# A third buffer for the second tile's weights, taken from the ring of gather slots

## Chip, cores and metric

The kernel runs on one core of a Trainium2 chip. The metric is device time in microseconds (us), the median of several executions; one more execution was profiled. Five engines work side by side, each through its own list of instructions: TensorE (PE; PEld is its weight load), VectorE (DVE), ScalarE (ACT), GpSimd (POOL) and SyncE (SP), which here only issues transfers. They tell each other of finished work by semaphores. Transfers between HBM and the on-chip memory run on 16 DMA engines that all issuers share.

## What is computed

Two transformer blocks in a row, on 256 positions of width 1024 in float32. The change touches the second block alone: an attention half, and then a feed-forward half that looks up experts in a table (PEER). Cut to what matters, for all 256 positions:

```python
proj = h @ w_in[l]                                   # 1024 x 2496, then two attentions
x = x + gate1 * (mixed @ w_out[l])                   # 1024 x 1024
h2 = rms_norm(x, g_ffn[l]) * (1.0 + scale2) + shift2
q = (h2 @ w_q).reshape(-1, 8, 128)                   # 1024 x 1024; 8 heads
# ... s1, s2: scores against two sets of 128 keys; best 16 pairs of each head -> expert, g
act = gelu(einsum('cd,chkd->chk', h2, u[expert]))    # 8 * 16 = 128 experts per position
out = einsum('chk,chkd->cd', g * act, v[expert])     # u, v: 16384 x 1024 each
x = x + gate2 * out
```

## The kernel before

The 256 positions are two tiles, 0 and 1, of 128 rows, one row per partition. The second block is staged so that tile 1's attention runs beside tile 0's look-up of experts, and tile 1's own look-up comes last.

**Gathers.** The tables u and v stand side by side as `peer_uv`, 8 KB a row. Gather n (n from 0 to 255: tile n // 128, expert n % 128) fetches one row for each of the 128 positions, 1 MB in all, by an indirect DMA that POOL issues (L2431). The gather's slot, 8 KB in each partition, is then used by four engines in turn: VectorE takes the dot product of the first half with the position's activations (L2244), ScalarE applies gelu (L1439), POOL multiplies the result into a diagonal matrix (`expert_diagonal`, L2403), and TensorE multiplies this diagonal with the second half of the slot and adds it up in PSUM (L1036, four matmul rows per gather; called the sum of gather n here, signalled by `pe_used`). Only then is the slot free.

**The ring of slots.** `slot_table` deals out the slots in turn: `SLOTS` to begin with, and at the gathers named in `JOIN` further ones that have come free by then. Before: 7 slots at first (`first_slot`, and six halves of the weight buffers `wr0` to `wr2`), an eighth in `xc` at gather 7, three more at gather 88 in the memory of tile 1's finished attention, and at gather 118 the two in which tile 1's weights had been. Thus eight slots serve gathers 7 to 87, eleven 88 to 117, and thirteen the rest. In the loop over n at the end of POOL's program, POOL first lays the diagonals up to `before + LEAD` (LEAD = 2), where `before` is the gather that had the slot last, then waits for the sum of `before`, and then issues. So a gather stands behind both waits, and all later gathers and diagonals stand behind it.

**Tile 1's weights.** Tile 1's projections read their weights in 18 pieces (two of 880 KB, sixteen of 1024 KB): `tok` 2, `qb` 2, `kb` 2, `qa` 2, `vb` 2, `wout` 4, `wpq` 4. Before, two buffers in the arena hold them by turns. SP issues pieces 0 and 1 early (L526) and piece j later, when piece j-2 has been used (L534; `PIECE_DONE` lists the signal for each). TensorE takes them between its sums in an order written out by hand: `until(tick)` does the sums up to tick - 2 and then the next bit of tile 1's work follows (L861, L888, L870, L1186 and L1007 are the matmuls that read pieces). VectorE and ScalarE have such lists too, with dot products and gelus up to a tick.

**Where tile 1's attention ends.** At tick 77 TensorE has done the sums to 74 and transposes tile 1's normalized mix (L852), which VectorE normalizes (L2077) only after dot product 79. The product with `w_out` (L1186) then runs in pieces between the sums from 75 on.

Of the kernel before, what the change touches and what calls it, by code (L numbers as in the profile page):

```python
# [14 lines left out]
P = 128  # L15
S = 256
NT = S // P
D = 1024
KT = D // P
# [7 lines left out]
SLOTS, DIAGS, LAG, LEAD = 7, 8, 2, 2  # L27
# [155 lines left out]
JOIN = {SLOTS: 1, 88: 3, 118: 2}  # L183
# [99 lines left out]
def program(nc, A, out):  # L283
    ctx = ExitStack()
    with ctx:
# [21 lines left out]
        first_slot = sb("first_slot", [P, 2 * D])  # L307
# [68 lines left out]
        piece = [region(50 + 8 * i, KT * 256) for i in range(2)]  # L376
# [40 lines left out]
        p_in = [sem(f"p_in{i}") for i in range(2)]  # L417
# [11 lines left out]
        gring = [wr[(wpq0 + i // 2 - 1) % NS][:, (i % 2) * 2 * D:(i % 2 + 1) * 2 * D] for i in range(SLOTS - 1)]  # L429
        gring = [first_slot[:, :]] + gring  # L430
        gring += [xc[:, 0:2 * D]] + [region(kb0, 2 * D) for kb0 in (8, 19, 70, 50, 58)]

        def piece_at(j):
            n = PIECE_FROM[j][2]
            return piece[j % 2][:, 0:KT * n].rearrange("p (k n) -> p k n", k=KT)

        def piece_land(j):
            return piece[j % 2][:, 0:KT * PIECE_FROM[j][2]]
# [23 lines left out]
        def _(sp):  # L462
# [18 lines left out]
            for i, (name, src, k, cols, _, _) in enumerate(blocks):  # L481
# [32 lines left out]
                if name == "tok":  # L514
# [10 lines left out]
                    for j in range(2):  # L525
                        sp.dma_start(piece_land(j), pieces[j]).then_inc(p_in[j % 2], 16)  # L526
# [4 lines left out]
            for j in range(2, len(pieces)):  # L531
                signal, count = PIECE_DONE[j - 2]
                sp.wait_ge(s[signal], count)
                sp.dma_start(piece_land(j), pieces[j]).then_inc(p_in[j % 2], 16)  # L534
# [12 lines left out]
        def _(pe):  # L547
# [295 lines left out]
            def landed_piece(j):  # L843
                pe.wait_ge(p_in[j % 2], 16 * (j // 2 + 1))
                return piece_at(j)
# [1509 lines left out]
        def _(pool):  # L2355
# [51 lines left out]
            for n in range(SETS):  # L2407
# [5 lines left out]
                if n == 1:  # L2413
                    pool.wait_ge(s["wout_ready"], 2)
                elif n == 3:
                    pool.wait_ge(s["pair_ready"], filled("pq01"))
                elif n == 5:
                    pool.wait_ge(s["pair_ready"], filled("pq03"))
                elif n == SLOTS:
                    pool.wait_ge(s["h2_done"], 1)  # L2420
                elif n in JOIN:
                    if JOIN[n] == 3:
                        pool.wait_ge(s["pv_ready"], 2 * UNITS)
                        pool.wait_ge(s["oss_done"], 4)
                    else:
                        pool.wait_ge(s["pair_ready"], filled("ks13b"))
# [31 lines left out]
```

## Time and profile before

| what | us |
|---|---|
| median of 3 runs | 1464.35 |
| lowest and highest run | 1464.03, 1465.04 |
| the profiled execution | 1460.45 |
| its span, first to last instruction | 1458.4 |
| TensorE busy / VectorE busy | 1330.5 / 860.1 |
| POOL busy / ScalarE busy | 430.8 / 284.8 |
| all indirect gathers in it | 256, from 762.5 us on |

Read it by stages: TensorE's 91% is an average over a first block that multiplies large matrices, and a last stage in which it has less to do. In the last stage, from the first gather on, the DMA engines are the busy ones. The profile's span starts with the first instruction; 2.05 us of the profiled execution lie outside it.

### The profile page before, as it was taken

Reading aid. Unit: us, or ns where it says so; the run is one execution under the profiler, and the core shown is the slowest. Engines: PE = TensorE matmul, PEld = TensorE weight load, DVE = VectorE, ACT = ScalarE, POOL = GpSimd, SP = SyncE. Lnnn points to the kernel's source line nnn. Section 1 sums busy time; section 2 is a strip of 40 time slices with the busy share of each in tenths; the row PEclk is TensorE's granted clock in tenths of the full one; section 3 lists DMA queues with packets and bytes.
Section 4 is the critical chain, followed back from the end, with each engine's and each line's share of the span. In section 5 each row is a group of like instructions: output and inputs, shape, how many; then the busy total and the mean of one; then the engine's idle time right before and its main releaser. Section 6 shows DMA issues by size and latency. Waiting matters only on the chain.

```text
span 1458.4 us, 14811 instructions
## 1 busy us (share of the span) xinstructions
PE 1330.5 (91%) x5269; PEld 863.7 (59%) x5269; DVE 860.1 (59%) x2028; ACT 284.8 (20%) x680; POOL 430.8 (30%) x547
## 2 busy tenths in 40 slices
PE   7999999999999999999998999988998777777786
PEld 6887888898868777767566644445552222222222
DVE  3558461236117888844357668775666677766654
ACT  2123101032010000013423124531221112111101
POOL 0002000120001000000005445664556555655551
PEclk9999999999999999999899999998999999999999
DMA  8343533311366888767339999998999999999995
GB/s 284 118 173 116 218 130 115 116 59 58 128 231 241 290 291 297 267 216 289 116 124 420 423 424 422 422 417 353 425 425 426 425 426 425 426 425 426 426 425 250
DMA packets 119369, 426.10 MB, mean 292 GB/s; under 512 B 10674, under 2 KB 34680, under 8 KB 84224
## 3 DMA queue, kind: packets, MB, share of 16 engines
q0 software_dynamic: 37072, 270.59, 44.4%
q1 hardware_dynamic: 82224, 154.57, 29.5%
q8 instruction: 42, 0.69, 0.2%
q14 instruction: 31, 0.25, 0.0%
HBM read 424.05 MB, written 1.08 MB: 292 GB/s over the span
## 4 chain that ended last, share of the span: by engine, by line
PE 61%; DMA 29%; ACT 3%; DVE 3%; issue 2%; POOL 2%; SPq 0%; POOLq 0%; DVEq 0%; ACTq 0%
PE psum L563 30%; DMA wr<-peer_uv,arena 13%; DMA arena<-peer_uv,arena 8%; PE psum L1036 7%; DMA xc<-peer_uv,arena 4%; PE psum L811 4%; DMA first_slot<-peer_uv,arena 3%; PE psum L888 2%; PE psum L787 2%; PE psum L861 1%; PE psum L608 1%; PE psum L1186 1%; POOL arena L2403 1%; PE psum L1054 1%; PE psum L1007 1%
## 5 line engine op out<-in xcount | busy, mean ns | idle before, releaser
L563 PE MATMUL psum<-hT,wr 128*128 128x256 f32 x1792 | 389.8, 379 | 1.6 <-DVE hT L1592 1.6
L563 PEld LDWEIGHTS psum<-hT,wr 128*128 128x128 f32 x1792 | 339.8, 190 | 50.8 <-issue 5.3
L1036 PE MATMUL psum<-wr,arena 128*128 128x512 f32 x576 | 279.3, 615 | 39.5 <-POOL arena L2403 39.3
L2244 DVE CUSTOM_DVE_ANT_0 wr<-psum,wr 128x1024 f32<-128x1024 f32 x144 | 176.1, 1223 | 118.2 <-DMA wr<-peer_uv,arena 117.6
L1036 PEld LDWEIGHTS psum<-wr,arena 128*128 128x128 f32 x576 | 102.9, 193 | 180.8 <-issue 179.9
L2403 POOL TENSOR_SCALAR arena<-cst,arena 128x128 f32<-128x128 f32 x256 | 121.9, 476 | 193.5 <-ACT arena L1439 187.7
L2431 POOL DMA_INDIRECT wr<-peer_uv,arena x144 | 143.9, 999 | 75.0 <-PE psum L1036 47.4
L1036 PE MATMUL psum<-arena 128*128 128x512 f32 x256 | 125.8, 616 | 33.6 <-POOL arena L2403 33.6
L1439 ACT ACTIVATE arena<-arena 128x1 f32<-128x1 f32 x256 | 50.9, 202 | 504.3 <-DVE arena L2244 503.9
L2244 DVE CUSTOM_DVE_ANT_0 arena<-psum,arena 128x1024 f32<-128x1024 f32 x64 | 78.4, 1224 | 55.1 <-DMA arena<-peer_uv,arena 55.1
L1036 PEld LDWEIGHTS psum<-arena 128*128 128x128 f32 x256 | 44.0, 190 | 111.4 <-issue 111.2
L2386 POOL TENSOR_TENSOR arena<-arena 128x512 f32<-128x512 f32 x11 | 16.9, 1536 | 217.4 <-DVE arena L1607 217.4
L1887 DVE SCALAR_TENSOR_TENSOR arena<-arena,csil 128x512 f32<-128x512 f32 x96 | 79.2, 825 | 3.0
L1605 DVE TENSOR_SCALAR arena<-psum,vec 128x256 f32<-128x256 f32 x68 | 29.7, 479 | 86.4 <-PE psum L563 78.5
L1607 DVE SCALAR_TENSOR_TENSOR arena<-psum,vec,arena 128x255 f32<-128x255 f32 (+1 forms) x160 | 69.8, 477 | 2.8
L2431 POOL DMA_INDIRECT arena<-peer_uv,arena x64 | 64.2, 1003 | 15.7 <-issue 12.4
L2374 POOL TENSOR_TENSOR arena<-arena,xc 128x512 f32<-128x512 f32 x12 | 17.0, 1445 | 167.6 <-PE psum L710 133.7
L2431 POOL DMA_INDIRECT first_slot<-peer_uv,arena x24 | 24.0, 1000 | 129.7 <-DVE arena L2192 116.5
L811 PE MATMUL psum<-wr,arena 128*128 128x512 f32 x128 | 55.6, 592 | 0.0
L563 PE MATMUL psum<-arena,wr 128*128 128x256 f32 x256 | 55.4, 379 | 0.0
L1036 PE MATMUL psum<-first_slot,arena 128*128 128x512 f32 x96 | 47.7, 621 | 7.1 <-POOL arena L2403 7.1
L563 PEld LDWEIGHTS psum<-arena,wr 128*128 128x128 f32 x256 | 48.6, 190 | 7.0 <-issue 0.5
(332 smaller groups left out, 1548.4 us busy)
## 6 DMA issues: line engine op xcount, KB each, us to landing
wr<-in_w_in SPq DMA_DIRECT2D x22, 2048.0 KB, 8.3
arena<-in_w_ada SPq DMA_DIRECT2D x12, 2048.0 KB, 9.7
wr<-in_w_up SPq DMA_DIRECT2D x22, 1024.0 KB, 7.8
arena<-piece SPq DMA_DIRECT2D x16, 1024.0 KB, 9.0
wr<-in_w_down SPq DMA_DIRECT2D x5, 2048.0 KB, 9.5
wr<-in_w_a_out SPq DMA_DIRECT2D x2, 2048.0 KB, 8.0
wr<-in_w_b_out SPq DMA_DIRECT2D x2, 2048.0 KB, 8.4
wr<-in_w_o SPq DMA_DIRECT2D x2, 2048.0 KB, 7.7
```

What stands on the lines that cost most here:

```text
L563: mm = nc.tensor.matmul(bank[p % 4][:, f * S:(f + 1) * S], slot(i)[:, k, c:c + P], act[:, k, :], start=k == 0, stop=k == KT - 1)
L787: mm = nc.tensor.matmul(bank[4 + 2 * n + t][:, :], sgb[:, k, t * P:(t + 1) * P], slot(23 + n)[:, k, :], start=k == 0, stop=k == KT - 1)
L811: mm = nc.tensor.matmul(bank[4 + 2 * n + t][:, :], act_ffn[:, f, t * P:(t + 1) * P], slot(i)[:, row, n * BANK:(n + 1) * BANK], start=f == ...
L888: mm = nc.tensor.matmul(o[:, f * P:(f + 1) * P], w[:, k, f * P:(f + 1) * P], hT[:, k, tiles_of[t]], start=k == 0, stop=k == KT - 1)
L1036: mm = nc.tensor.matmul(bank[(6, 0)[t] + half][:, :], diag[:, n % DIAGS, :], gring[slot_of][:, D + half * BANK:D + (half + 1) * BANK], sta ...
L1439: A_(col, dots[:, t, c:c + 1], ACT.Gelu).then_inc(s["gelu_done"], 1)
L1605: ins = V.tensor_scalar(dst[:, n, :], src[:, n, :], w, None, ALU.mult)
L1607: ins = V.scalar_tensor_tensor(out=dst[:, n, back:S], in0=src[:, n, 0:S - back], scalar=w, in1=dst[:, n, back:S], op0=ALU.mult, op1=ALU.add)
L1887: ins = V.scalar_tensor_tensor(out=part, in0=ada[j % 2][:, k, :], scalar=csil[:, k:k + 1], in1=part, op0=ALU.mult, op1=ALU.add)
L2244: V.tensor_tensor_reduce(gring[slot_of][:, 0:D], h2[t], gring[slot_of][:, 0:D], 1.0, 0.0, ALU.mult, ALU.add, dots[:, t, c:c + 1]).then_inc ...
L2403: G.tensor_scalar(diag[:, n % DIAGS, :], ident, wgt[:, t, c:c + 1], gsoft[:, t, c:c + 1], ALU.mult, ALU.mult).then_inc(s["diag_done"], 1)
L2431: G.indirect_dma_start(gring[slot_of], None, A["peer_uv"], bass.IndirectOffsetOnAxis(ap=eid[:, t, c:c + 1], axis=0)).then_inc(g_in[slot_of ...
```

## The change

One slot of the ring, `first_slot`, becomes `third_piece`, a third buffer for pieces. `SLOTS` goes from 7 to 6, so the slot in `xc` joins at gather 6 and seven slots serve gathers 6 to 87, ten 88 to 117. At gather 118 three slots join, this buffer among them, and thirteen serve the rest as before. SP issues pieces 0 to 2 early, and piece j when piece j-3 has been used. POOL's waits for the weight buffers move down by one gather, since the ring now begins with them. The wait at gather 118 is now the one that is written for a count of 3.

```diff
-SLOTS, DIAGS, LAG, LEAD = 7, 8, 2, 2
+SLOTS, DIAGS, LAG, LEAD = 6, 8, 2, 2
...
-JOIN = {SLOTS: 1, 88: 3, 118: 2}
+JOIN = {SLOTS: 1, 88: 3, 118: 3}
...
-        first_slot = sb("first_slot", [P, 2 * D])
+        third_piece = sb("third_piece", [P, KT * 256])
...
-        piece = [region(50 + 8 * i, KT * 256) for i in range(2)]
+        piece = [region(50, KT * 256), region(58, KT * 256), third_piece[:, :]]
...
-        gring = [wr[(wpq0 + i // 2 - 1) % NS][:, (i % 2) * 2 * D:(i % 2 + 1) * 2 * D] for i in range(SLOTS - 1)]
-        gring = [first_slot[:, :]] + gring
-        gring += [xc[:, 0:2 * D]] + [region(kb0, 2 * D) for kb0 in (8, 19, 70, 50, 58)]
+        gring = [wr[(wpq0 + i // 2 - 1) % NS][:, (i % 2) * 2 * D:(i % 2 + 1) * 2 * D] for i in range(SLOTS)]
+        gring += [xc[:, 0:2 * D]] + [region(kb0, 2 * D) for kb0 in (8, 19, 70, 50, 58)] + [third_piece[:, :]]
...
-            return piece[j % 2][:, 0:KT * n].rearrange("p (k n) -> p k n", k=KT)
+            return piece[j % 3][:, 0:KT * n].rearrange("p (k n) -> p k n", k=KT)
...
-            for j in range(2, len(pieces)):
-                signal, count = PIECE_DONE[j - 2]
+            for j in range(3, len(pieces)):
+                signal, count = PIECE_DONE[j - 3]
                 sp.wait_ge(s[signal], count)
-                sp.dma_start(piece_land(j), pieces[j]).then_inc(p_in[j % 2], 16)
+                sp.dma_start(piece_land(j), pieces[j]).then_inc(p_in[j % 3], 16)
...
-                pe.wait_ge(p_in[j % 2], 16 * (j // 2 + 1))
+                pe.wait_ge(p_in[j % 3], 16 * (j // 3 + 1))
...
-                if n == 1:
+                if n == 0:
                     pool.wait_ge(s["wout_ready"], 2)
-                elif n == 3:
+                elif n == 2:
                     pool.wait_ge(s["pair_ready"], filled("pq01"))
-                elif n == 5:
+                elif n == 4:
                     pool.wait_ge(s["pair_ready"], filled("pq03"))
```

What this does to the order of instructions, at three places. First SP, from the early pieces on, before; rows with "waits" name the semaphores that SP waits for first:

```order
L526 DMA arena<-piece0 128x1760 [waits ada_used]
L526 DMA arena<-piece1 128x1760
L497 DMA wr1<-in_w_in_2 128x8x512 [waits down_ready]
L497 DMA wr2<-in_w_in_2 128x8x512 [waits down_ready]
L497 DMA wr0<-in_w_in_2 128x8x512 [waits pair_ready]
L497 DMA wr1<-in_w_in_2 128x8x512 [waits pair_ready]
L497 DMA wr2<-in_w_out_2 128x8x512 [waits pair_ready]
L497 DMA wr0<-in_w_out_2 128x8x512 [waits pair_ready]
L497 DMA wr1<-in_w_peer_q_2 128x8x512 [waits pair_ready]
L497 DMA wr2<-in_w_peer_q_2 128x8x512 [waits wout_ready]
L534 DMA arena<-piece2 128x2048 [waits piece_used]
L534 DMA arena<-piece3 128x2048 [waits pair_ready]
```

And the same stretch of SP now, with the new buffer under its name:

```order
L525 DMA arena<-piece0 128x1760 [waits ada_used]
L525 DMA arena<-piece1 128x1760
L525 DMA third_piece<-piece2 128x2048
L496 DMA wr1<-in_w_in_2 128x8x512 [waits down_ready]
L496 DMA wr2<-in_w_in_2 128x8x512 [waits down_ready]
L496 DMA wr0<-in_w_in_2 128x8x512 [waits pair_ready]
L496 DMA wr1<-in_w_in_2 128x8x512 [waits pair_ready]
L496 DMA wr2<-in_w_out_2 128x8x512 [waits pair_ready]
L496 DMA wr0<-in_w_out_2 128x8x512 [waits pair_ready]
L496 DMA wr1<-in_w_peer_q_2 128x8x512 [waits pair_ready]
L496 DMA wr2<-in_w_peer_q_2 128x8x512 [waits wout_ready]
L533 DMA arena<-piece3 128x2048 [waits piece_used]
```

Piece 2 has moved ahead of eight loads of weights, and piece 3 stands behind the wait that piece 2 had.

Second, POOL where the gathers begin, before (gathers 0 to 8; L2403 is a diagonal):

```order
L2431 DMA first_slot<-peer_uv,arena 128x2048 [waits eid_done]
L2431 DMA wr0<-peer_uv,arena 128x2048 [waits wout_ready]
L2431 DMA wr0<-peer_uv,arena 128x2048
L2431 DMA wr1<-peer_uv,arena 128x2048 [waits pair_ready]
L2431 DMA wr1<-peer_uv,arena 128x2048
L2431 DMA wr2<-peer_uv,arena 128x2048 [waits pair_ready]
L2431 DMA wr2<-peer_uv,arena 128x2048
L2431 DMA xc<-peer_uv,arena 128x2048 [waits h2_done]
L2403 TENSOR_SCALAR arena<-cst,arena 128x128 [waits gelu_done,norm_done]
L2403 TENSOR_SCALAR arena<-cst,arena 128x128 [waits gelu_done] x2
L2431 DMA first_slot<-peer_uv,arena 128x2048 [waits pe_used]
```

And POOL there now (gathers 0 to 7):

```order
L2430 DMA wr0<-peer_uv,arena 128x2048 [waits eid_done,wout_ready]
L2430 DMA wr0<-peer_uv,arena 128x2048
L2430 DMA wr1<-peer_uv,arena 128x2048 [waits pair_ready]
L2430 DMA wr1<-peer_uv,arena 128x2048
L2430 DMA wr2<-peer_uv,arena 128x2048 [waits pair_ready]
L2430 DMA wr2<-peer_uv,arena 128x2048
L2430 DMA xc<-peer_uv,arena 128x2048 [waits h2_done]
L2402 TENSOR_SCALAR arena<-cst,arena 128x128 [waits gelu_done,norm_done]
L2402 TENSOR_SCALAR arena<-cst,arena 128x128 [waits gelu_done] x2
L2430 DMA wr0<-peer_uv,arena 128x2048 [waits pe_used]
```

Seven gathers instead of eight stand ahead of the first diagonals, and the first gather that waits for a sum is number 7 instead of 8.

Third, POOL where three slots join at gather 88 (the three rows of arena slots, one of them standing for two), with gathers 86 and 87 ahead of them, before:

```order
L2431 DMA wr2<-peer_uv,arena 128x2048 [waits pe_used]
L2403 TENSOR_SCALAR arena<-cst,arena 128x128 [waits gelu_done,pe_used]
L2431 DMA xc<-peer_uv,arena 128x2048 [waits pe_used]
L2431 DMA arena<-peer_uv,arena 128x2048 [waits oss_done,pv_ready]
L2431 DMA arena<-peer_uv,arena 128x2048 x2
L2403 TENSOR_SCALAR arena<-cst,arena 128x128 [waits gelu_done,pe_used]
L2431 DMA first_slot<-peer_uv,arena 128x2048 [waits pe_used]
```

And POOL there now:

```order
L2430 DMA wr1<-peer_uv,arena 128x2048 [waits pe_used]
L2402 TENSOR_SCALAR arena<-cst,arena 128x128 [waits gelu_done,pe_used]
L2430 DMA wr1<-peer_uv,arena 128x2048 [waits pe_used]
L2430 DMA arena<-peer_uv,arena 128x2048 [waits oss_done,pv_ready]
L2430 DMA arena<-peer_uv,arena 128x2048 x2
L2402 TENSOR_SCALAR arena<-cst,arena 128x128 [waits gelu_done,pe_used]
L2430 DMA wr2<-peer_uv,arena 128x2048 [waits pe_used]
```

Gather 87 has moved from the slot in `xc`, last held by gather 79, to one last held by gather 80; the three that join stand right behind it in both.

## Rows read from the trace of the kernel before

**Rows 1.** The page's slices: rate of all DMA, 40 equal parts of the span

```profile
GB/s 284 118 173 116 218 130 115 116 59 58 128 231 241 290 291 297 267 216 289 116 124 420 423 424 422 422 417 353 425 425 426 425 426 425 426 425 426 426 425 250
```

**Rows 2.** Table of stretches: busy time of each engine, clock, DMA share and rate

```profile
core 0: us, PE busy (x) PEld busy (x) DVE busy (x) ACT busy (x) POOL busy (x), PEclk, DMA share, GB/s
650.00:657.00 7.00, 5.55 (x20) 2.73 (x19) 3.71 (x8) 2.95 (x7) 0.00 (x0) 1.00 0.73 313
657.00:660.00 3.00, 3.00 (x9) 1.41 (x8) 1.29 (x2) 0.03 (x1) 0.00 (x0) 1.00 0.13 11
868.00:990.00 122.00, 108.89 (x333) 52.68 (x332) 96.74 (x281) 55.85 (x126) 69.22 (x94) 0.95 1.01 421
990.00:1000.00 10.00, 10.00 (x28) 5.96 (x28) 6.54 (x15) 0.61 (x3) 2.90 (x4) 0.78 0.56 185
1000.00:1067.00 67.00, 64.18 (x261) 38.94 (x260) 40.00 (x104) 16.70 (x39) 37.86 (x49) 1.00 1.00 421
1067.00:1445.00 378.00, 300.84 (x663) 109.76 (x662) 250.87 (x628) 58.63 (x186) 216.11 (x296) 1.00 1.00 422
```

**Rows 3.** Chain that ended last, 960 to 1000 us: start, us, what

```profile
974.59 12.59 DMA xc<-peer_uv,arena
...
988.54 0.50 DVE xc L2077
...
989.08 1.12 PE psum L852 x4
```

**Rows 4.** Timeline of POOL: start, us, instruction, [idle before it, ended by]

```profile
977.14 1.00 POOL L2431 DMA_INDIRECT first_slot<-peer_uv,arena  x1 [0.26 <-issue]
...
982.06 1.00 POOL L2431 DMA_INDIRECT wr<-peer_uv,arena  x1 [0.20 <-issue]
...
993.89 1.00 POOL L2431 DMA_INDIRECT wr<-peer_uv,arena  x1 [7.51 <-PE psum L1036]
...
997.83 1.00 POOL L2431 DMA_INDIRECT wr<-peer_uv,arena  x1 [2.46 <-PE psum L1036]
...
1007.74 0.94 POOL L2431 DMA_INDIRECT arena<-peer_uv,arena  x1 [0.30 <-issue]
```

**Rows 5.** Timeline of VectorE: the first dot product behind the hole

```profile
999.66 1.23 DVE L2244 CUSTOM_DVE_ANT_0 wr<-psum,wr 128x1024 f32<-128x1024 f32 x1 [3.22 <-DMA wr<-peer_uv,arena]
```

**Rows 6.** SP's issues of pieces: ns each, first and last start; timeline row for 744.93

```profile
L526 SPq DMA_DIRECT2D arena<-piece x2: 433/939/1445, 643.1 to 644.6; - x2
744.93 3.31 SPq L534 DMA_DIRECT2D arena<-piece  x2
L534 SPq DMA_DIRECT2D arena<-piece x8: 327/328/328, 786.8 to 856.0; - x8
L534 SPq DMA_DIRECT2D arena<-piece x6: 327/328/328, 999.3 to 1055.5; - x6
```

**Rows 7.** Groups from 800 us on: busy, mean ns | idle before, ended by

```profile
L1007 PE MATMUL psum<-hT,arena 128*128 128x128 f32 x128 | 15.8, 276 | 1.8 <-ACT arena L1351 1.8
...
L1186 PE MATMUL psum<-arena,hT 128*128 128x256 f32 x64 | 15.7, 389 | 0.0
L870 PE MATMUL psum<-arena,hT 128*128 128x256 f32 x64 | 15.1, 379 | 0.0
```

**Rows 8.** POOL's gathers issued from 868 to 982 us, 46 of them

```profile
DMA to landing us min/median/max: 8.4/10.7/12.6
```

**Rows 9.** The same for the one gather issued at 993.89 us

```profile
DMA to landing us min/median/max: 5.7/5.7/5.7
```

**Rows 10.** POOL issues of gathers 43 and 68; VectorE's dot products 42 and 67

```profile
887.82 1.00 POOL L2431 DMA_INDIRECT wr<-peer_uv,arena  x1 [0.20 <-issue]
894.39 1.22 DVE L2244 CUSTOM_DVE_ANT_0 wr<-psum,wr 128x1024 f32<-128x1024 f32 x1
950.53 1.00 POOL L2431 DMA_INDIRECT wr<-peer_uv,arena  x1 [0.20 <-ACT arena L1439]
956.46 1.23 DVE L2244 CUSTOM_DVE_ANT_0 wr<-psum,wr 128x1024 f32<-128x1024 f32 x1 [0.46 <-DMA wr<-peer_uv,arena]
```

**Rows 11.** Timeline of TensorE: the sum of gather 80

```profile
1007.72 1.88 PE L1036 MATMUL psum<-first_slot,arena 128*128 128x512 f32 x4
```

**Rows 12.** POOL's gathers issued from 1007 to 1085 us, from gather 87 on

```profile
DMA to landing us min/median/max: 9.1/20.2/25.4
```

More of the change, by code:

```diff
@@ L416, in program @@
         g_in = [sem(f"g_in{i}") for i in range(SLOTS + sum(JOIN.values()))]
-        p_in = [sem(f"p_in{i}") for i in range(2)]
+        p_in = [sem(f"p_in{i}") for i in range(3)]
         bank_free = [sem(f"bank_free{i}") for i in range(4)]
@@ L428, in program @@
         wpq0 = next(i for i, b in enumerate(blocks) if b[0] == "wpq")
-        gring = [wr[(wpq0 + i // 2 - 1) % NS][:, (i % 2) * 2 * D:(i % 2 + 1) * 2 * D] for i in range(SLOTS - 1)]
-        gring = [first_slot[:, :]] + gring
-        gring += [xc[:, 0:2 * D]] + [region(kb0, 2 * D) for kb0 in (8, 19, 70, 50, 58)]
+        gring = [wr[(wpq0 + i // 2 - 1) % NS][:, (i % 2) * 2 * D:(i % 2 + 1) * 2 * D] for i in range(SLOTS)]
+        gring += [xc[:, 0:2 * D]] + [region(kb0, 2 * D) for kb0 in (8, 19, 70, 50, 58)] + [third_piece[:, :]]
         def piece_at(j):
             n = PIECE_FROM[j][2]
-            return piece[j % 2][:, 0:KT * n].rearrange("p (k n) -> p k n", k=KT)
+            return piece[j % 3][:, 0:KT * n].rearrange("p (k n) -> p k n", k=KT)
         def piece_land(j):
-            return piece[j % 2][:, 0:KT * PIECE_FROM[j][2]]
+            return piece[j % 3][:, 0:KT * PIECE_FROM[j][2]]
         def filled(name):
@@ L524, in _ @@
                     sp.wait_ge(s["ada_used"], 12)
-                    for j in range(2):
-                        sp.dma_start(piece_land(j), pieces[j]).then_inc(p_in[j % 2], 16)
+                    for j in range(3):
+                        sp.dma_start(piece_land(j), pieces[j]).then_inc(p_in[j % 3], 16)
                 if name == "wo" and blocks[i - 1][0] == "wo":
@@ L529, in _ @@
                     sp.dma_start(nfg, A["norm_final_g"].partition_broadcast(P)).then_inc(s["row_in"], 16)
-            for j in range(2, len(pieces)):
-                signal, count = PIECE_DONE[j - 2]
+            for j in range(3, len(pieces)):
+                signal, count = PIECE_DONE[j - 3]
                 sp.wait_ge(s[signal], count)
-                sp.dma_start(piece_land(j), pieces[j]).then_inc(p_in[j % 2], 16)
+                sp.dma_start(piece_land(j), pieces[j]).then_inc(p_in[j % 3], 16)
             sp.wait_ge(s["eid_done"], H)
```

## Prediction

> **What bounds the kernel now.** I read the page's slices first: from the 22nd of the 40 slices to the last but one the GB/s stand between 417 and 426, with one exception, the 28th at 353 [rows 1]. The table of stretches says the same with the DMA engines' share: 1.01 over 868 to 990 us, 1.00 from 1000 us on, but 0.56 and 185 GB/s from 990 to 1000 us [rows 2]. So the last 680 us are a stream of gathers of 1 MB each at some 421 GB/s, and nothing else decides the end: the time is the moment at which the stream starts again after that one hole, plus the bytes still to come divided by the rate. A buffer, a wait or an earlier load matters only if it changes the length of a gap in this stream, or the bytes on either side of the hole.
>
> Whose hole is it? Numbering helps: until gather 87 the slot xc holds gathers 7, 15, ..., 79, 87, so the xc gather that lands at 974.59 + 12.59 = 987.18 us is gather 79. VectorE takes its dot product, then normalizes, and only at 989.08 us can TensorE transpose [rows 3]; TensorE stood before that transpose, in its own order, with the sum of gather 75 behind it. POOL sees this as follows: gather 82 goes out at 982.06, then POOL idles 7.51 us for TensorE, and gather 83 goes out at 993.89, because with eight slots it takes the slot of gather 75 [rows 4]. All that was issued by then has been moved, and the next data, gather 83's, is used at 999.66 [rows 5].
>
> **The ring gets one slot shorter.** Gather n now takes the slot of gather n-7 instead of n-8 up to 87, and the diagonals that POOL lays ahead of a gather move by one too. The start of POOL's order, shown with the change, makes it plain: behind the first three diagonals stands gather 7 where gather 8 stood. Every wait that POOL passes is therefore the same wait, passed at the same moment, with a gather that is one lower in number: gather n goes out when gather n+1 went out. At the hole this means that the issue at 993.89 is gather 82's. One more gather stands behind the hole. Its price is 1,048,576 bytes at 421 GB/s [rows 2], 2.49 us. **Term 1: +2.49 us.**
>
> **The pieces of weights shift by one as well.** A piece is 1024 KB, the size of a gather, and costs the stream the same 2.49 us when it moves while the stream is full. With three buffers, piece j waits for what piece j-1 waited for, so pieces go out at the same moments with numbers one higher, and one more goes out at the very start. Before: 2 at 643.1 and 644.6, 2 from 744.93, 8 from 786.8 to 856.0, 6 from 999.3 to 1055.5 [rows 6]. After: 3, 2, 8 and 5. Between the stream's start and the hole there are 8 in both; behind the hole there is one less. **Term 2: -2.49 us.** The extra early piece has room: the engines move 11 GB/s from 657 to 660 us [rows 2].
>
> Does an earlier piece help TensorE directly? The three groups of matmuls that read pieces, L870, L1186 and L1007, show idle time of 0.0, 0.0 and 1.8 us, and the 1.8 is ended by ScalarE, none by a piece [rows 7]. So nothing is gained there: 0.
>
> **The moment of restart stays.** It hangs on gather 79's landing, and in front of it the stream carries the same 80 gathers and 8 pieces. Gather 79 itself goes out a place later, when gather 80 went out, at 977.14 [rows 4]; it is in the queue 10 us before its landing at 987.18.
>
> **Whether seven slots keep the stream full** is the one cost that this trace doesn't show. I call the time from issue to landing the lead. From 868 to 982 us it was 8.4 at least and 10.7 in the median, with the stream full [rows 8]; gather 83, issued into an empty queue, needed 5.7 [rows 9]. The new lead of gather n is its old landing less the old issue of n+1. For gather 67 that is 956.46 - 950.53 = 5.9, for 42 it is 894.39 - 887.82 = 6.6 [rows 10]; over all 78 gathers from 4 to 81 these are the two shortest, and none is under 5.7. A gather that has 5.7 loses nothing, so the cost is 0 from this side. From the other side, 8.4 is the least that was seen to keep the stream full: then an ordinary turn of the ring slips by what 42 lacks, 8.4 - 6.6 = 1.8, and the turn with 67 by 2.5; for the five turns from gather 40 to 74 that is 4 x 1.8 + 2.5 = 9.7 us. Below nothing there is nothing: a gather that goes out later can't land earlier. Between 0 and 9.7 I take 0.1, near the 5.7, since that row measures what a gather needs from issue to landing, while 8.4 is only what happened to be there. **Term 3: +0.1.**
>
> By the Trainium skill ("DMA: Bandwidth & Descriptors", on the anatomy of a DMA from GpSimd) a DMA takes about 2.0 us plus its bytes at 436 GB/s, an estimate of 4.4 us for 1 MB. The trace shows 5.7 for it, and the measurement decides; by 4.4 the shortest lead would have 1.5 us to spare instead of 0.2, and term 3 would be 0.
>
> **After the hole** three slots join at gather 88 in both. In POOL's order, shown with the change, a gather of the ring, 87, stands right ahead of them. It now waits for the sum of gather 80, which ends at 1007.72 + 1.88 = 1009.60 [rows 11], where before the first joining gather went out at 1007.74 [rows 4]: 2.1 us later. The leads from here on run from 9.1 to a median of 20.2 [rows 12], so 2.1 us, and the one slot that is missing until 118, are covered. At 118 the piece buffers join all three together, the ring has 13 slots as before, and the end of the stream is as before: 0. If that cover were gone, each turn would slip by up to 2.49.
>
> **The sum.** 2.49 - 2.49 + 0.1 on the profiled execution, 1460.45 us: 1460.55. That execution is 3.9 us under the median of the runs, 1464.35; the same distance above gives **1464.5 us**.
>
> **The rivals.**
> First, slower: seven slots don't hold the stream. The place is gathers 40 to 74, where the leads become short. It decides from a needed lead of about 7.0 us on: then 4 x 0.4 + 1.1 = 2.7 us are lost, about 0.2%, and at 8.4 the 9.7 us above: 1467 to 1474, some 1470 in the middle. For it speaks that no gather in a full stream was seen with less than 8.4; against it speak the 5.7 of gather 83. Under "Perfetto Trace Analysis", on optimization strategy, the Trainium skill says that consistent bubbles on the engine that should be saturated can mean too few buffers; taking a buffer from the saturated stream is what would cause them. Rows 2 show none at eight slots. 0.12.
>
> Second, the early piece isn't free: it goes out just ahead of SP's next load of weights, and if that load starts later, TensorE's chain slips by up to the 2.49 us that term 2 gave back: 1467.0. Against it: 650 to 657 us has a share of 0.73 and 657 to 660 of 0.13 [rows 2], that is 1.9 + 2.6 = 4.5 us of free time for 2.5. 0.08.
>
> Third, the piece is given back but the hole takes no toll: gather 82 would have to slip into the slack of the restart, where issues are 4 us apart (993.89 to 997.83 [rows 4]) and the engines are not full. Then 1462.0. Against it: the issues of the restart are tied to TensorE's sums, one gather each. 0.06.
>
> **How the numbers follow.** The forecast has 0.74. A measurement of this kernel can tell about 0.2%, 2.9 us. The forecast, the second rival and most of the third lie within it: 0.82 same. The first gives 0.14 slower with a little of the second; 0.04 is left for faster. For 8 in 10 the range takes the forecast, its runs' spread of about 1 us, the second rival and a needed lead a little above what I take: 1463.0 to 1467.2.
>
> **What would show it.** In the new profile the hole should start some 2.5 us earlier and end at the same moment, about 994; eight pieces should go out between 786 and 856 and five behind the hole; the least lead before the hole should be near 5.9 with the share still 1.01 from 868 to 987. If the share there is under 0.98, or the landing of gather 79 comes after 988, the first rival is at work; if the stream's first gather goes out later than before, the second.

## The result, and the profile after

The change made the kernel slower, by about 5 us: 1469.03 us in the median (1464.39 to 1474.49) against 1464.05 (1460.51 to 1465.24) for the kernel before in the same session, a ratio of 1.003 with a 95% interval of 1.002 to 1.004. The prediction was 1464.5 us, within 1463.0 to 1467.2, with 0.82 for no difference. The first rival, a ring too shallow for the stream, is what happened. The profiled execution of after took 1468.97 us, its span 1466.4, so it stands for the median well. That of before, 1460.45, was one of the quickest of its kind; this will matter.

The page's slices of the kernel after, rate of all DMA, to be held against [rows 1]:

```profile
GB/s 282 117 173 115 213 132 115 115 59 58 132 227 250 293 292 295 247 243 288 115 157 397 423 422 406 420 374 342 425 425 424 425 425 426 425 426 425 424 425 243
```

In [rows 1] one slice stood out, the 28th. Here the 25th has 406 and the 27th 374 as well: the stream loses bytes well ahead of the hole. The table of stretches of after says the same (its columns are those of [rows 2]: busy time of each engine, granted clock, DMA share, GB/s):

```profile
650.00:657.00 7.00, 5.55 (x20) 2.81 (x19) 2.76 (x6) 3.53 (x8) 0.00 (x0) 1.00 1.03 434
657.00:660.00 3.00, 3.00 (x9) 1.32 (x8) 0.97 (x4) 0.67 (x2) 0.00 (x0) 1.00 0.52 213
868.00:990.00 122.00, 113.34 (x332) 54.14 (x332) 93.68 (x271) 51.52 (x117) 67.89 (x94) 0.94 1.00 402
990.00:1000.00 10.00, 3.57 (x8) 2.01 (x9) 6.56 (x17) 4.32 (x10) 0.82 (x2) 0.57 0.80 334
1000.00:1010.00 10.00, 10.00 (x31) 6.04 (x30) 3.87 (x11) 0.61 (x3) 4.35 (x6) 0.92 0.62 213
1067.00:1445.00 378.00, 304.38 (x701) 115.49 (x700) 251.60 (x638) 62.21 (x192) 220.17 (x300) 0.99 1.01 425
```

From 868 to 990 us 402 GB/s stand where [rows 2] had 421. Over 122 us this is 2.3 MB, some 5.5 us of the stream: about what the change lost in the median, while the spans of the two profiled executions lie 8.0 us apart. The share of busy DMA engines is 1.00 all the same. The extra piece found its room at 650 to 660 us, and behind 1067 us the rate is the old one or a little above.

Where it was lost is seen in VectorE's dot products, since a dot product starts soon after its gather has landed (for gathers 35 to 79 of before within 0.7 us; the trace of after holds no landing times of its gathers). The table gives the start of some of them, in us of each trace's span, and the differences. It takes in the traces of the experiments below, so that one table serves for all. "Eight" and "seven" say which ring the gathers up to 81 had; run 7 had seven to gather 39 and run 8 from gather 40 on.

```
trace                    gather 0     41      66      74     104 |  0-41  41-66  66-74  74-104
before            eight    768.34  891.88  953.99  974.79 1070.58 | 123.5   62.1   20.8    95.8
12 before again   eight    768.70  892.91  955.73  976.94 1071.34 | 124.2   62.8   21.2    94.4
2  tight 82-87    eight    767.72  894.34  956.32  977.08 1074.62 | 126.6   62.0   20.8    97.5
4  late turn      eight    771.55  896.43  962.31  982.26 1074.10 | 124.9   65.9   20.0    91.8
7  tight 7-39     7/8      770.08  899.41  961.48  982.56 1076.69 | 129.3   62.1   21.1    94.1
8  tight 40-81    8/7      772.10  896.51  961.82  983.12 1077.87 | 124.4   65.3   21.3    94.8
1  tight 7-81     seven    769.72  901.03  965.94  989.90 1085.13 | 131.3   64.9   24.0    95.2
3  ring only      seven    772.33  896.98  960.98  982.32 1080.14 | 124.6   64.0   21.3    97.8
6  late turn+ring seven    769.54  896.30  961.66  982.37 1074.22 | 126.8   65.4   20.7    91.9
after             seven    769.43  894.68  958.15  982.11 1077.46 | 125.2   63.5   24.0    95.4
```

In after, 0 to 41 takes 1.7 us more than in before, 41 to 66 takes 1.4 more, 66 to 74 takes 3.2 more, and 74 to 104, with the hole in it, takes 0.4 less. The prediction's two terms of 2.49 stand in the last column and cancel; what it called 0.1 stands in the three before. Single traces scatter by several us. In each of these three stretches five traces have one ring and five the other; the medians with seven slots are longer by 2.4, 2.8 and 0.5 us.

Two places in after show how it goes. First gathers 41 to 43. POOL's issues and the diagonal ahead of gather 42, from its timeline (start, us, instruction, idle before it and what ended that):

```profile
886.95 1.01 POOL L2430 DMA_INDIRECT xc<-peer_uv,arena  x1 [1.73 <-PE psum L1035]
...
889.79 0.45 POOL L2402 TENSOR_SCALAR arena<-cst,arena 128x128 f32<-128x128 f32 x1 [1.83 <-ACT arena L1438]
890.44 1.00 POOL L2430 DMA_INDIRECT wr<-peer_uv,arena  x1 [0.20 <-issue]
...
892.10 1.00 POOL L2430 DMA_INDIRECT wr<-peer_uv,arena  x1 [0.18 <-issue]
```

And the dot products of the same three, from VectorE's timeline:

```profile
894.68 1.23 DVE L2243 CUSTOM_DVE_ANT_0 xc<-psum,xc 128x1024 f32<-128x1024 f32 x1 [0.52 <-DMA xc<-peer_uv,arena]
897.18 1.22 DVE L2243 CUSTOM_DVE_ANT_0 wr<-psum,wr 128x1024 f32<-128x1024 f32 x1
900.72 1.23 DVE L2243 CUSTOM_DVE_ANT_0 wr<-psum,wr 128x1024 f32<-128x1024 f32 x1 [0.86 <-DMA wr<-peer_uv,arena]
```

Gather 42 is the one whose new lead the prediction gave as 6.6 us. It got 897.18 - 890.44 = 6.7 at most, and it is on time, 2.50 behind gather 41. What held it back wasn't a slot but the diagonal of gather 37, which POOL lays ahead of it (42 - 7 + LEAD) and which waited 1.83 us for a gelu of ScalarE. The one that is late is gather 43: 3.54 us behind 42 instead of 2.5. Its own 8.6 us look ample, but they are long because it is late. When 42 went out, at most 40 and 41 were still outstanding, by the starts of the dot products (39's at 890.07), and from 896 to 899 us the rate is 330 GB/s.

Second, gathers 62 to 70. TensorE's timeline in after:

```profile
954.59 3.75 PE L1035 MATMUL psum<-xc,arena 128*128 128x512 f32 x4 [3.24 <-POOL arena L2402]
958.27 2.07 PE L955 MATMUL psum<-arena 64*128 64x256 f32 x4
960.27 3.78 PE L1035 MATMUL psum<-wr,arena 128*128 128x512 f32 x4
```

These two sums take 3.75 and 3.78 us, twice the usual 1.88 [rows 11]. The stretches of after around them show the granted clock (third number from the end; 1.00 is 2.4 GHz, 0.50 is 1.2) and the rate:

```profile
943.00:954.00 11.00, 8.35 (x28) 4.12 (x28) 8.61 (x23) 7.03 (x15) 4.06 (x7) 0.99 1.01 422
954.00:964.00 10.00, 9.41 (x13) 3.90 (x14) 7.26 (x22) 0.61 (x3) 4.80 (x7) 0.50 0.97 354
964.00:976.00 12.00, 12.00 (x41) 6.25 (x40) 7.26 (x24) 8.32 (x16) 8.29 (x12) 1.00 0.94 343
```

And the same place in before:

```profile
939.00:950.00 11.00, 8.24 (x28) 4.01 (x27) 8.77 (x23) 7.03 (x15) 4.04 (x7) 1.00 1.01 424
950.00:954.00 4.00, 3.53 (x5) 1.30 (x6) 2.89 (x9) 0.41 (x2) 3.23 (x5) 0.57 1.01 418
954.00:960.00 6.00, 6.00 (x25) 3.65 (x26) 5.42 (x15) 2.78 (x6) 3.60 (x5) 1.00 1.00 403
```

In both, TensorE idled 3.24 us for a diagonal and then ran at the lower clock, 0.5 of full speed; in before for some 3.4 us, in after for 10. The diagonal, gather 62's, was late on POOL itself, which waited 4.98 us for its gelu. The first line is POOL's in before. The next two are POOL's in after, with gather 67 behind the diagonal. The last three are ScalarE's in after:

```profile
949.88 0.45 POOL L2403 TENSOR_SCALAR arena<-cst,arena 128x128 f32<-128x128 f32 x1 [4.98 <-ACT arena L1439]
...
954.00 0.45 POOL L2402 TENSOR_SCALAR arena<-cst,arena 128x128 f32<-128x128 f32 x1 [4.98 <-ACT arena L1438]
954.64 1.00 POOL L2430 DMA_INDIRECT wr<-peer_uv,arena  x1 [0.20 <-ACT arena L1438]
...
947.70 1.28 ACT L1395 ACT_TABLE_LOAD   x1
...
950.72 1.28 ACT L1412 ACT_TABLE_LOAD   x1
...
952.33 1.28 ACT L1438 ACT_TABLE_LOAD   x1
```

Between two gelus ScalarE does an exponential and a square root for tile 1's attention here, with a table load of 1.28 us ahead of each and another ahead of the next gelu. With eight slots gather 68 stands behind this diagonal, with seven gather 67; [rows 10] show it as the issue at 950.53. So both of the short leads that the prediction found are waits for a gelu. POOL's waits from 868 to 982 us in after (us in total, times, longest):

```profile
POOL arena L2402 <- ACT arena L1438: 23.6, 15, 5.0
POOL wr L2430 <- PE psum L1035: 16.7, 10, 4.2
```

The waits of diagonals for gelus are as long in before, 23.7 us in all; all waits for sums together grow from 16.6 to 23.0. With the sums late, POOL waits, here for gather 70 (first line), and from 964 to 976 us the rate is 343 GB/s. The other lines are the restart behind the hole, gathers 82 to 84, to be held against [rows 4]:

```profile
964.33 1.00 POOL L2430 DMA_INDIRECT wr<-peer_uv,arena  x1 [4.23 <-PE psum L1035]
...
1001.23 1.00 POOL L2430 DMA_INDIRECT wr<-peer_uv,arena  x1 [7.57 <-PE psum L1035]
...
1005.07 1.00 POOL L2430 DMA_INDIRECT xc<-peer_uv,arena  x1 [2.35 <-PE psum L1035]
...
1008.51 1.00 POOL L2430 DMA_INDIRECT wr<-peer_uv,arena  x1 [1.95 <-ACT arena L1438]
```

The restart is gather 82's, as predicted, after the same idle time (7.57 for 7.51), but at 1001.23 instead of 993.89: the hole has moved, not grown. SP's pieces went as predicted too, three early, eight between 786 and 860, five behind the hole (SP's timeline, then its issues by line with duration, first and last start):

```profile
644.44 1.62 SPq L525 DMA_DIRECT2D arena<-piece  x2
646.10 0.43 SPq L525 DMA_DIRECT2D third_piece<-piece  x1
```

```profile
L533 SPq DMA_DIRECT2D arena<-piece x5: 327/328/328, 798.6 to 859.1; - x5
L533 SPq DMA_DIRECT2D third_piece<-piece x3: 328/328/328, 789.9 to 850.5; - x3
...
L533 SPq DMA_DIRECT2D arena<-piece x3: 328/328/328, 1006.6 to 1032.4; - x3
L533 SPq DMA_DIRECT2D third_piece<-piece x2: 327/328/328, 1015.2 to 1051.5; - x2
```

### The profile page after: what moved, and what is told of

It reads as the page before. It is cut to its first block, busy times and chain, and to the rows that moved or that the text cites. A ratio compares the mean times of both kernels' runs of the same rounds, so it can differ in the third digit from the quotient of the medians.

```text
span 1466.4 us, 14813 instructions
## 1 busy us (share of the span) xinstructions
PE 1336.0 (91%) x5269; PEld 869.2 (59%) x5269; DVE 860.8 (59%) x2028; ACT 285.4 (19%) x680; POOL 430.3 (29%) x547
## 4 chain that ended last, share of the span: by engine, by line
PE 61%; DMA 28%; DVE 3%; ACT 3%; issue 2%; POOL 2%; SPq 0%; POOLq 0%; DVEq 0%; ACTq 0%
PE psum L562 30%; DMA wr<-peer_uv,arena 17%; PE psum L1035 7%; DMA arena<-peer_uv,arena 6%; DMA xc<-peer_uv,arena 4%; PE psum L810 4%; PE psum L887 2%; PE psum L786 2%; DMA third_piece<-peer_uv,arena 2%; PE psum L860 2%; PE psum L869 1%; PE psum L607 1%; PE psum L1185 1%; PE psum L1006 1%; PE psum L1053 1%
## 5 line engine op out<-in xcount | busy, mean ns | idle before, releaser
L1035 PE MATMUL psum<-wr,arena 128*128 128x512 f32 x624 | 305.1, 621 | 41.7 <-POOL arena L2402 41.6
L2243 DVE CUSTOM_DVE_ANT_0 wr<-psum,wr 128x1024 f32<-128x1024 f32 x156 | 190.8, 1223 | 134.6 <-DMA wr<-peer_uv,arena 134.5
L1035 PEld LDWEIGHTS psum<-wr,arena 128*128 128x128 f32 x624 | 114.2, 196 | 195.1 <-issue 193.7
L2430 POOL DMA_INDIRECT wr<-peer_uv,arena x156 | 157.2, 1008 | 216.3 <-DVE arena L2191 116.3
L1035 PE MATMUL psum<-xc,arena 128*128 128x512 f32 x100 | 49.8, 622 | 7.7 <-POOL arena L2402 7.7
L810 PE MATMUL psum<-wr,arena 128*128 128x512 f32 x128 | 55.6, 592 | 0.0
L1328 ACT ACTIVATE arena<-arena 128x512 f32<-128x512 f32 x11 | 6.9, 630 | 189.4 <-DVE arena L1606 189.4
```

The costliest lines, as they stand in the source:

```text
L810: mm = nc.tensor.matmul(bank[4 + 2 * n + t][:, :], act_ffn[:, f, t * P:(t + 1) * P], slot(i)[:, row, n * BANK:(n + 1) * BANK], start=f == ...
L1035: mm = nc.tensor.matmul(bank[(6, 0)[t] + half][:, :], diag[:, n % DIAGS, :], gring[slot_of][:, D + half * BANK:D + (half + 1) * BANK], sta ...
L2243: V.tensor_tensor_reduce(gring[slot_of][:, 0:D], h2[t], gring[slot_of][:, 0:D], 1.0, 0.0, ALU.mult, ALU.add, dots[:, t, c:c + 1]).then_inc ...
L2430: G.indirect_dma_start(gring[slot_of], None, A["peer_uv"], bass.IndirectOffsetOnAxis(ap=eid[:, t, c:c + 1], axis=0)).then_inc(g_in[slot_of ...
```

## The experiments

Theory A: the ring of seven is too shallow for the stream. Its rivals are the prediction on record (seven slots hold, the loss is elsewhere) and theory B (the third early piece causes it). All times of before below are from the sessions of the runs beside them: 1462.87 us in the median for runs 1 to 4, 1463.60 for 5 to 8, 1463.39 for 9 to 12. A loss or gain in us is the ratio's share of that median.

**Run 1: the waits of a seven-slot ring alone.** Nothing else of the change is made. The edit moves both waits that hang on `before`, the one for a sum and the one for diagonals.

```diff
                 slot_of, _, before = GATHER[n]
+                if 7 <= n < 82:
+                    before = n - 7
                 while before is not None and laid <= before + LEAD:
```

> The kernel before with its eight slots and two piece buffers, but POOL passes gathers 7 to 81 under the waits of a seven-slot ring (the sum of gather n-7, and the diagonals laid ahead to match). Buffers, pieces and everything from gather 82 on stay. Theory A (the ring of seven is too shallow): nearly all of the 5 us appear here, 1464 + 5 to 7 = 1469 to 1471 us, the landing of gather 79 slips by 5 to 7 us against before, and the rate from 868 to 987 us is near 403 GB/s instead of 421. The prediction on record (seven slots hold the stream): 1464.1 us, +0.1. Theory B (the third early piece and SP's order cost it): 0, since the pieces are untouched.

1470.39 us against 1462.87, ratio 1.0048 (1.0034 to 1.0062): 7.0 us, between 5.0 and 9.1. That is what theory A says; the prediction's 0.1 is out, and theory B explains none of this, since the pieces are as before. The stretches of this run:

```profile
868.00:990.00 122.00, 115.41 (x321) 54.54 (x322) 88.92 (x262) 50.78 (x114) 65.08 (x90) 0.90 0.98 381
960.00:971.00 11.00, 8.57 (x12) 3.68 (x13) 8.26 (x23) 2.34 (x7) 4.80 (x7) 0.58 0.94 349
```

381 GB/s is below the 403 expected, and the dot product of gather 79 starts 15.1 us later than in before (1002.33 against 987.20), not 5 to 7. The profiled execution was the longest of its runs (1476.06 us), and that of before one of the quickest. This execution too had a low clock at gather 63's sum, and 66 to 74 took 24.0 us as in after.

**Runs 7 and 8: the same, on either side of gather 40.** The edit is that of run 1 with `7 <= n < 40` and with `40 <= n < 82`.

> The kernel before, but only gathers 7 to 39 wait as in a seven-slot ring. If the loss goes by the leads in the trace of before (14 to 17 us there, but for the last few), 0 to 1 us: 1463 to 1464. If sums that TensorE delivers late in an execution count as much as the short leads, half of the 7 us of the whole stretch: 1466.

> The kernel before, but only gathers 40 to 81 wait as in a seven-slot ring; here stand the short leads. By the leads: nearly all of the 7 us, 1469 to 1470. If late sums count as much: half of it, 1466 to 1467. The prediction's 0.1: 1463.

Run 7: 1465.72 us, ratio 1.0017 (1.0004 to 1.0031), 2.5 us. Run 8: 1466.47 us, ratio 1.0014 (1.0002 to 1.0027), 2.0 us. So the loss isn't confined to gathers 40 to 74, where the prediction's rival had put it; the first half, whose leads in the trace of before are 15.9 us in the median (issues from 780 to 860 us), loses about as much. The two halves add to 4.5 us and run 1 lost 7.0; the intervals overlap widely, so where between 4.5 and 7 term 3 lies stays open.

**Run 2: term 1 alone.** The edit of run 1 with `82 <= n < 88`.

> The kernel before, but only gathers 82 to 87 wait as in a seven-slot ring: gather 82 now stands behind TensorE's transposes, where gather 83 was the first. Term 1 alone. The prediction's first step: one more gather behind the hole, +2.5 us, 1466.5. The third rival on record (the restart has slack): 0. Theory A says nothing of this stretch.

1466.25 us, ratio 1.0017 (1.0004 to 1.0030): 2.5 us, as expected. In the table 74 to 104 takes 97.5 us; the five traces that have the hole and the old order of both gathers and pieces around it (before, 12, 7, 8, 1) take 94.1 to 95.8, 94.9 on average. The third rival on record is out.

**Run 3: the changed ring, the old pieces.**

```diff
-            return piece[j % 3][:, 0:KT * n].rearrange("p (k n) -> p k n", k=KT)
+            return piece[j % 2][:, 0:KT * n].rearrange("p (k n) -> p k n", k=KT)
...
-                    for j in range(3):
+                    for j in range(2):
...
-            for j in range(3, len(pieces)):
-                signal, count = PIECE_DONE[j - 3]
+            for j in range(2, len(pieces)):
+                signal, count = PIECE_DONE[j - 2]
```

> The changed kernel, but its pieces use two buffers by turns as before, and the third buffer lies idle until gather 118: 2 early pieces, 2, 8, and 6 behind the hole. Theory A: the loss of the changed kernel stays and term 2 is no longer given back, so 2.5 us above the changed kernel, 1471.5. Theory B (the third early piece causes the loss): the loss of 5 us goes and only term 1 is left, 1464 + 2.6 = 1466.6. Had the third piece given nothing back, it would equal the changed kernel, 1469.

1470.02 us, ratio 1.0049 (1.0032 to 1.0065), 7.2 us above before, 2.2 more than the changed kernel's 5.0. Theory B is out: it expected 1466.6, and without the third early piece the loss isn't gone. Whether it is larger than the changed kernel's can't be told by the times, since the intervals overlap. The traces speak for it: 74 to 104 takes 97.8 us here and 97.5 in run 2, which also has one more gather behind the hole and the old pieces, but 95.4 in after. So the third buffer gives back about what term 2 said.

**Run 5: what a gather needs in a running stream.** The disputed number by itself.

```diff
+PHASES = ((1, 16), (2, 32), (3, 32), (4, 32), (5, 32))
...
+            for window, count in PHASES:
+                for j in range(count):
+                    if j >= window:
+                        landed(n - window)
...
+                    G.indirect_dma_start(ring[n % SLOTS][:, :], None, A["peer_uv"], ...)
```

> A kernel of gathers alone, 144 of 1 MB each with 8 KB rows at random indices as in the stream; everything else of the computation is left out and the output is a copy of the input. POOL issues gather n as soon as gather n-W has landed: 16 gathers with W = 1, then 32 each with W = 2, 3, 4 and 5. It measures the lead that a gather needs in a running stream. The prediction's 5.7 us: W = 1 some 6.0 us a gather, W = 2 some 3.0, and the full 2.49 from W = 3 on (a lead of 7.5). The other bound, 8.4 us: W = 3 still stays above, 8.4/3 = 2.8 us, and only W = 4 (a lead of 10) is full.

The stretches of this run, of which there is one execution, one within each W from 1 to 5 (only VectorE and POOL run here; the last two numbers are the DMA share and GB/s):

```profile
30.00:100.00 70.00, 0.00 (x0) 10.66 (x12) 1.00 0.50 178
115.00:200.00 85.00, 0.00 (x0) 26.21 (x28) 1.00 0.91 343
225.00:290.00 65.00, 0.00 (x0) 20.62 (x23) 1.00 0.96 358
320.00:376.00 56.00, 0.00 (x0) 21.02 (x23) 1.00 1.01 423
405.00:460.00 55.00, 0.00 (x0) 20.60 (x22) 1.00 1.01 423
```

And POOL's gathers in the same stretches for W = 1, 2 and 3, first and last issue and the time to landing (minimum, median, maximum):

```profile
L73 POOL DMA_INDIRECT slot<-peer_uv,eid x12: 936/936/938, 33.8 to 99.6; - x12
DMA to landing us min/median/max: 5.2/5.4/5.6
...
L73 POOL DMA_INDIRECT slot<-peer_uv,eid x28: 936/936/938, 115.8 to 197.7; - x28
DMA to landing us min/median/max: 5.2/5.3/5.7
...
L73 POOL DMA_INDIRECT slot<-peer_uv,eid x23: 936/936/938, 225.5 to 290.0; - x23
DMA to landing us min/median/max: 6.7/7.9/8.7
```

The table of DMA issues for W = 4 gives the median time to landing as its last number:

```profile
slot<-peer_uv,eid POOLq DMA_INDIRECT x28, 9.2
```

One gather every (99.6 - 33.8)/11 = 5.98 us with one outstanding, 3.03 with two, 2.93 with three, and 2.49 with four. The 5.7 us of [rows 9] are right for a gather that is alone. But three outstanding don't fill the stream: they lose 15% of it. Four do. From a landing to the next issue pass 4 x 2.49 - 9.2 = 0.8 us, so at the full rate three would leave a lead of 3 x 2.49 - 0.8 = 6.7 us, and that isn't enough; four leave 9.2, which is. What the gathers take with three, 7.9 in the median, is my estimate of the need, close to the prediction's other bound, 8.4. The share of busy engines is 0.96 at 358 GB/s: it hardly tells a starved stream from a full one, the rate does.

**Run 4: shrinking the hole in the kernel before.**

```diff
-            until(T_TURN)
+            until(T_TURN + 3)
             turn("mb1", 1, 4, 11)
```

> The kernel before, with one number changed on TensorE alone: the sums of gathers 75, 76 and 77 stand ahead of the transposes of tile 1's normalized mix, not behind them. TensorE idles there anyway for VectorE's normalization, so three more gathers (83 to 85) go out before the hole. If the hole is what sets the end, up to the 5.7 us of bytes that it loses come back: 1464 - 4 to 5.7 = 1458 to 1460. Rival: the transposes slip by what the three sums take (3 x 1.9 us), the hole only moves and stays as long: 1464, or up to 5.6 us slower.

1460.37 us, ratio 0.9985 (0.9974 to 0.9995): 2.2 us faster, a gain, but half of the least that was expected. It is the fastest version measured here. 74 to 104 takes 91.8 us, 3.1 less than the average of the five above, so the order does what it should. The expectation took the hole's loss, 5.7 us, as all that could come back; why less did isn't shown.

**Run 6: the same edit in the changed kernel.**

> The changed kernel with TensorE's sums of gathers 75 to 77 ahead of the transposes, as in the run of the kernel before with that order (1460.4 us). Theory A: without the hole it no longer matters on which side of it a gather or a piece lies, so terms 1 and 2 both vanish and only the loss of the shallow ring is left between the two: 1460.4 + 5 to 7 = 1465.5 to 1467.5 us. The prediction's 0.1 for the ring: 1460.5. If term 1 (one gather more behind a hole) stays while term 2 goes: 1468 to 1470.

1464.01 us, ratio 0.9999 (0.9982 to 1.0016). 74 to 104 takes 91.9 us, the 91.8 of run 4. This agrees with theory A, by which terms 1 and 2 both vanish, but doesn't show it, since two terms of 2.49 that both stay would cancel too. That term 1 stays while term 2 goes, 1468 to 1470, is out. What is left between runs 6 and 4 is the ring's loss, by the ratios 2.1 us and by the medians 3.6, less than the 5 to 7 expected; with these intervals, neither 0 nor 5 is excluded by this pair alone.

**Runs 9 to 11: giving slots back earlier.**

```diff
-                while summed[0] < min(tick - LAG, SETS):
+                while summed[0] < min(tick - (LAG - 1 if 30 <= tick < 77 else LAG), SETS):
```

> The changed kernel, but from tick 30 to 76 TensorE does each sum one tick earlier in its own order, ahead of the attention work of that tick; all else stays. Theory A (slots come back too late for seven of them): what gathers 40 to 81 lose, 2 to 2.5 us, comes back in part, 1466.5 to 1468 instead of 1469. Rival: the sums are late because TensorE is slow or busy, not because of their place; then the order does nothing, or TensorE waits for gathers with the attention behind it and the kernel is slower, 1469 to 1473.

> The same earlier sums in the kernel before, with its eight slots. By the window run a gather needs a lead of 8.5 to 9.2 us in a running stream, and between gathers 41 and 60 the eight-slot ring gives 8.4 to 10: Theory A expects a small gain here too, 0.5 to 2 us (1461.5 to 1463). Rival: none or a loss, 1463.5 to 1467.

> The kernel before with both: earlier sums from tick 30 to 76, and the sums of gathers 75 to 77 ahead of the transposes. If both gains add: 1460.4 - 0.5 to 2 = 1458.5 to 1460. Rival: the earlier sums delay the attention, so the transposes come later: 1460.5 to 1464.

Run 9 (the changed kernel): 1472.55 us, ratio 1.0063 (1.0046 to 1.0079). Run 10 (before): 1470.35, ratio 1.0037 (1.0023 to 1.0051). Run 11 (with the edit of run 4): 1467.12, ratio 1.0027 (1.0013 to 1.0041). All three are slower, and the remedy that I drew from theory A fails. Run 9 lies where its rival had put it; runs 10 and 11 lie 3 us above the ranges of theirs (1463.5 to 1467 and 1460.5 to 1464). The waits of TensorE in run 10 from 868 to 987 us (who waited for whom: us in total, times, longest), and then those of before:

```profile
PE psum L1036 <- POOL arena L2403: 13.6, 10, 3.2
```

```profile
PE psum L1036 <- POOL arena L2403: 4.3, 5, 3.2
```

TensorE now comes to a sum before its diagonal is laid and stands there, 9.3 us more in all, with the attention behind it. The diagonals are late too: from 868 to 982 us POOL's waits for gelus ahead of them come to 39.1 us, against 23.7 in before. So in this stretch an earlier place in TensorE's order doesn't help, since the sum then waits for its diagonal.

**Run 12: the kernel before, a second trace.**

> The kernel before once more, for a second trace of it; the prediction was read from an execution of 1460.45 us, 3.9 us under the median. Theory A: an execution near the median loses 2 to 4 us in the eight-slot ring ahead of the hole, at leads under 9 us, as the traces of the two runs that share this stretch do (2.9 and 4.3 us by gather 78). Rival: the ring of eight is full in it too, and the 3.9 us lie ahead of the first gather.

1461.53 us. Landing of gather 74 against gather 0 is 1.8 us later than in the first trace (124.2 + 62.8 + 21.2 against 123.5 + 62.1 + 20.8), and 1.4 of it comes back at the hole. Runs 2 and 4, whose ring is the same up to there, are 2.9 and 4.3 later. So the eight-slot ring too isn't always full, and the trace that the prediction was read from is the fullest of the four. This execution was itself under the median, so it doesn't tell how much an execution at the median loses.

## Why the prediction was wrong, step by step

- **One slot shorter, one more gather behind the hole, +2.49.** Right in its mechanism and size: the restart is gather 82's after the same 7.5 us, and run 2 measured 2.5 (0.6 to 4.4).
- **One piece less behind the hole, -2.49.** Right: 3, 2, 8 and 5 pieces, and run 3 without it takes 2.4 us more from 74 to 104, by one trace of each. The first gather did go out 1.2 us later than in before, which the prediction named as the sign of its second rival; but the first early piece was already 1.3 us later (644.44 for 643.1 [rows 6]), ahead of any difference, and in the traces with two early pieces gather 0's dot product starts anywhere from 767.72 to 772.33, with 769.43 in after. So nothing points to a cost of the extra early piece.
- **The moment of restart stays, and term 3, +0.1.** This is the step that failed: seven slots don't keep the stream full, and the restart came 7.3 us later (1001.23 for 993.89). The ring's loss is 7.0 us by run 1 and 4.5 by its two halves, against 0.1. Three things in its working were wrong.
  - *The choice between the bounds.* I took 5.7 us from gather 83 because it "measures what a gather needs", and set 8.4 aside as "only what happened to be there". Run 5 shows the opposite. 5.7 us is what one gather needs alone; a stream needs more than 6.7, and some 8. With 8.4 the prediction's own sum gave 9.7 us, which overshoots the 4.5 to 7 about as far as 0.1 falls short, and it put all of it behind gather 40, where run 8 finds 2.0.
  - *The price was looked for at the gather with the short lead alone.* With a lead of 6.7 gather 42 landed on time and gather 43 late. There the short lead was the mark of a queue that had run down, and the loss fell on what came next.
  - *"The same wait, passed at the same moment".* That held the one execution of before as fixed. It was the fullest of the four traces with its ring. In other executions TensorE is late by some us at various places, as in after at 954 to 964 us, and the eight slots absorb most of that: in run 12 and run 7, 66 to 74 takes 21.2 and 21.1 us against 20.8. With seven slots it takes 20.7 to 21.3 us in three traces and 24.0 in the two in which the low clock there lasted some 10 us.
- **After the hole, 0.** Nothing speaks against it: 425 GB/s from 1067 us on, and from gather 104's dot product to the end of the span 388.9 us against 387.8 in before, where the ten traces of the table take 387.6 to 388.9. Its 2.1 us are 1.9 by its own two numbers; nothing hangs on that.
- **The signs named.** Gather 79's landing after 988 came true: its dot product starts at 994.54. A share under 0.98 didn't (1.00), although the first rival was at work; run 5 shows how little the share tells. The least lead was 5.7 us, near the 5.9 named, but at gather 70 (964.33 to its dot product at 970.06). The hole didn't start 2.5 us earlier but 7.3 later. The range was too narrow above, because I gave the rival 0.12 on a needed lead that no row had measured in a full stream.
- **By the Trainium skill** ("DMA: Bandwidth & Descriptors", on the anatomy of a DMA from GpSimd) a DMA is 2.0 us plus bytes at 436 GB/s. That is a price for one DMA, and run 5 with W = 1 lies 1 us above it: 5.4 us for the estimated 4.4. Taken as what a stream needs, it would have made term 3 nothing at all. The page "Perfetto Trace Analysis" of the Trainium skill, on optimization strategy, had the right warning, too few buffers. In this case the gaps show in the rate and hardly in the busy share of the DMA engines (402 GB/s at 1.00 from 868 to 990 us).

A sum that would have done better was at hand. A turn of the ring is 7 x 2.49 = 17.4 us. From the start of a dot product to the end of its sum passed 7.9 us in the median of gathers 40 to 74 of before, worked out from the two engines' timelines. That leaves 9.5 us for the hand-over (0.8) and the lead (some 8, by run 5): less than 1 us to spare, where half of the sums come later than the median. Eight slots leave 12.0. The other wait has a sum of its own. With seven slots gather n stands behind the diagonal of gather n-5, so 5 x 2.49 = 12.45 us must hold the lead, 0.2 us up to the issue, and the time from the start of a dot product to the end of its diagonal: some 4.2 us are left for that, and with eight slots some 6.7. In gathers 40 to 74 of before it took 3.9 us in the median and 6.1 at most, from the timelines of VectorE and POOL. Both sums are estimates.

What stays open: how much of the 4.5 to 7 us comes through the waits for sums and how much through those of the diagonals for gelus, since run 1 moves both together and no run has seven slots with the diagonals of eight (a LEAD of 1). Open too is how much is the low clock of TensorE and how much the ring's depth without it. Both kinds of loss stand in the table (41 to 66 takes 63.5 to 65.4 us with seven slots, and 62.0 to 62.8 with eight but for one trace of 65.9, run 4, whose clock stood at half from 879 to 889 us), but no run here controlled the clock.

## What to carry to other kernels

Size a ring by its turn: slots times the time of one transfer must cover the time in use plus the lead that a *running* stream needs, and that lead is measured with several transfers outstanding, not from one sent into an empty queue. Do the same sum for every wait in the issuer's order that moves with the number of slots; here the diagonals had one of their own. Read the time in use from more than one execution, since a spare slot is there for the late ones. And where the bounds of an unknown cost lie as far apart as 0 and 9.7 us, either measure it or let the range reach both.

## What was not expected of the hardware

- Two or three outstanding gathers of 1 MB run at nearly the same 343 and 358 GB/s, and the fourth lifts them to 423 (run 5). With two, a gather still lands 5.3 us after its issue, with three 7.9, with four 9.2.
- The busy share of the DMA engines stays at 0.94 to 1.00 while the rate drops to 343 to 402 GB/s (after, from 868 to 990 us).
- After the same idle time of 3.24 us at the same instruction, TensorE's clock stood at half for some 3.4 us in one execution and for 10 in another (before and after, at gather 62's sum), and in a third (run 6) the sum behind it took 1.95 us, at full clock.
